# Row statistics of nine norms summed across partitions by one all-ones product, with the inverse root taken by ScalarE

**Profile.** How to read it: one execution, slowest core, us unless ns; L and a number is a source line. 1 busy time by engine, 2 the same in 40 slices (tenths; PEclk the granted TensorE clock), 3 DMA queues, 4 the chain that set the end, 5 groups by cost and what they waited for, 6 DMA issues and landing times.

```text
span 2658.0 us, 34453 instructions
## 1 busy us (share of the span) xinstructions
PE 2546.5 (96%) x12236; PEld 2130.7 (80%) x12236; DVE 1258.6 (47%) x1926; ACT 793.2 (30%) x1686; POOL 1793.7 (67%) x1581
## 2 busy tenths in 40 slices
PE   7789989999999899999999989999999999999998
PEld 5688878888887788888888767888887888788886
DVE  7967755333117743332078865333115445533312
ACT  2247652111006821110046642111005554211101
POOL 7756667666667777666678867666666567666662
PEclk9899999999999999999999999999999999999998
DMA  3210002222221022223221212222221112222222
GB/s 135 84 56 17 17 32 87 95 97 100 95 87 56 33 80 95 96 100 101 95 72 64 72 40 72 95 95 95 97 93 57 64 64 72 73 101 96 95 95 72
DMA packets 58119, 208.65 MB, mean 78 GB/s; under 512 B 6496, under 2 KB 6752, under 8 KB 58016
## 3 DMA queue, kind: packets, MB, share of 16 engines
q1 hardware_dynamic: 57744, 206.88, 22.9%
q10 hardware_dynamic: 272, 0.39, 0.0%
HBM read 205.09 MB, written 2.16 MB: 78 GB/s over the span
## 4 chain that ended last, share of the span: by engine, by line
PE 76%; DVE 12%; POOL 7%; ACT 3%; issue 2%; DMA 1%; SPq 0%; ACTq 0%; DVEq 0%; POOLq 0%
PE PS L803 22%; PE PS L804 22%; PE PS L805 22%; POOL WL L560 3%; DVE BLK L2157 2%; POOL WH L558 1%; PE PS L983 1%; PE PS L836 1%; DVE GTL L2264 1%; DVE NM L2207 1%; DVE RD L2504 1%; PE PS L1182 1%; DMA raw<-stream 1%; DVE PC L2450 1%; ACT GP L1558 1%
## 5 line engine op out<-in xcount | busy, mean ns | idle before, releaser
L560 POOL TENSOR_TENSOR WL<-raw,WH 128x1024 fp32r<-128x1024 f32 x380 | 918.9, 2418 | 31.7
L803 PE MATMUL PS<-HH,WH 128*128 128x512 f32 x2272 | 901.3, 397 | 31.7 <-POOL WL L560 8.7
L805 PE MATMUL PS<-HH,WL 128*128 128x512 f32 x2272 | 891.2, 392 | 0.0
L804 PE MATMUL PS<-HL,WH 128*128 128x512 f32 x2272 | 891.0, 392 | 0.0
L803 PEld LDWEIGHTS PS<-HH,WH 128*128 128x128 f32 x2272 | 430.8, 190 | 135.6 <-issue 18.7
L805 PEld LDWEIGHTS PS<-HH,WL 128*128 128x128 f32 x2272 | 430.2, 189 | 91.5
L804 PEld LDWEIGHTS PS<-HL,WH 128*128 128x128 f32 x2272 | 430.8, 190 | 85.6
L557 POOL TENSOR_TENSOR WH<-raw,SC 128x32 fp32r<-128x32 f32 x380 | 116.6, 307 | 506.6 <-DMA raw<-stream 488.6
L558 POOL TENSOR_SCALAR WH<-raw 128x992 fp32r<-128x992 f32 x380 | 409.2, 1077 | 0.0
L803 PE MATMUL PS<-GH,WH 128*128 (+1 forms) x704 | 273.9, 389 | 0.0
L804 PE MATMUL PS<-GL,WH 128*128 (+1 forms) x704 | 273.9, 389 | 0.0
(11 more groups left out here) (354 smaller groups left out, 3602.6 us busy)
## 6 DMA issues: line engine op xcount, KB each, us to landing
raw<-stream SPq DMA_DIRECT2D x380, 512.0 KB, 3.2
X<-x SPq DMA_DIRECT2D x4, 512.0 KB, 5.0
out<-X SPq DMA_DIRECT2D x8, 256.0 KB, 2.0
PR<-params SPq DMA_DIRECT2D x1, 536.0 KB, 7.1
spare_raw_nsa<-stream SPq DMA_DIRECT2D x1, 512.0 KB, 3.1
spare_raw_swa<-stream SPq DMA_DIRECT2D x1, 512.0 KB, 4.5
spare_raw_diff<-stream SPq DMA_DIRECT2D x1, 512.0 KB, 4.9
spare_raw_fox<-stream SPq DMA_DIRECT2D x1, 512.0 KB, 4.0
```

The lines of the kernel that those rows point to most:

```text
L560: pool.tensor_tensor(WL[:, w], raw[:, w], hi.bitcast(F32), ALU.subtract).then_inc(chunk_split, 1)
L803: pe.matmul(to, h, his[k], start=start and k == 0, stop=False)
L804: pe.matmul(to, h, los[k], start=False, stop=False)
L805: last = pe.matmul(to, l, his[k], start=False, stop=stop and k == n_k - 1)
```

**Timings so far.**

| | before |
|---|---|
| median time | 2652.37 us |
| profiled execution, its time | 2659.84 us |
| its span | 2658.0 us |
| mean granted clock of TensorE | 0.983 |
| TensorE, weight loads | busy 96%, 80% of the span |
| VectorE, ScalarE, GpSimd | busy 47%, 30%, 67% |
| chain that ended last: TensorE, VectorE, GpSimd, ScalarE | 76%, 12%, 7%, 3% |

**Computes.**

```python
def rms_norm(x, gain):
    y = x * lax.rsqrt(jnp.mean(x * x, axis=-1, keepdims=True) + 1e-6)
    return y * gain

def layer_norm(x, g, b):
    mu = x.mean(-1, keepdims=True)
    var = jnp.square(x - mu).mean(-1, keepdims=True)
    return (x - mu) * lax.rsqrt(var + 1e-5) * g + b

def first_block(x, ...):            # DEPTH = 2, RMS norms
    for i in range(2):
        x = x + mixer_i(rms_norm(x, norm_mix[i]))
        x = x + conv_ffn(rms_norm(x, norm_ffn[i]), ...)
    return rms_norm(x, norm_final)

def second_block(h, ...):           # DEPTH = 2, layer norms
    for i in range(2):
        h = layer_norm(ALPHA * h + mixer_i(h), ln1_g[i], ln1_b[i])
        h = layer_norm(ALPHA * h + conv_ffn_2(h, ...), ln2_g[i], ln2_b[i])
    return h
```

**Patch.** The sums over partitions are now taken with the all-ones block ONE_F as the stationary operand and the 512 tokens as columns, so that every partition holds the sum of its token. The row factor is computed on all 512 columns: the logarithm on ScalarE, then exp of minus half of it into the bank PS[3]. The diagonal blocks, the root and the reciprocal on 128 by 4 elements, the four products of one column each and the `keep_busy` calls ahead of the factor are gone. In the layer norms ScalarE squares the mean and stores minus the mean in WK[4], and GpSimd centres tiles 5, 6 and 7.

```diff
+CENTRED_BY_DVE = 5
@@ gpsimd
+            def centre_late(k):
+                if NORMS[k][0] == "ln":
+                    pool.wait_ge(mean_kept, k - 4)
+                    for t in range(CENTRED_BY_DVE, KT):
+                        pool.tensor_tensor(tile(X, t), tile(X, t), WK[:, 4], ALU.add).then_inc(centred_pool, 1)
             def norm_lo(k):
+                centre_late(k)
                 for t in range(1, KT, 2):
...
             split(done, N_CHUNKS)
+            centre_late(8)
@@ tensor, norm(k)
-                if k:
-                    pe.wait_ge(x_updated, KT * (k - 1) + 4)
-                    keep_busy(7, 12)
                 if ln:
                     pe.wait_ge(x_added, (KT - 2) * (k - 4))
                     pe.matmul(PS[:, 2], ONE_F[:], WK[:, 5], start=True, stop=False)
                 pe.wait_ge(added, (KT - 2) * (k + 1))
-                for b in range(QT):
-                    pe.matmul(PS[:, 4 + b, 0:1], WK[:, 4, b * P:(b + 1) * P], ONE_F[:, 0:1], start=True, stop=False)
+                pe.matmul(PS[:, 4], ONE_F[:], WK[:, 4], start=True, stop=False)
                 if ln:
                     pe.wait_ge(x_updated, KT * k)
-                    for b in range(QT):
-                        pe.matmul(PS[:, 1, b:b + 1], WK[:, 5, b * P:(b + 1) * P], ONE_F[:, 0:1], start=True, stop=False)
-                        last = pe.matmul(PS[:, 1, b:b + 1], tile(X, KT - 1, b * P, P), ONE_F[:, 0:1], start=False, stop=True)
-                    last.then_inc(x_summed, 1)
+                    pe.matmul(PS[:, 2], ONE_F[:], tile(X, KT - 1), start=False, stop=True).then_inc(means_ready, 1)
                 pe.wait_ge(squared, KT * (k + 1))
-                for b in range(QT):
-                    last = pe.matmul(PS[:, 4 + b, 0:1], WK[:, 1, b * P:(b + 1) * P], ONE_F[:, 0:1], start=False, stop=True)
-                last.then_inc(summed, 1)
-                if ln:
-                    pe.matmul(PS[:, 2], ONE_F[:], tile(X, KT - 1), start=False, stop=True).then_inc(means_ready, 1)
-                if k:
-                    keep_busy(0, 4 if ln else 6)
-                pe.wait_ge(diag_ready, k + 1)
-                pe.matmul(PS[:, 3], ONE_F[:], WK[:, 5], start=True, stop=True).then_inc(scale_ready, 1)
+                pe.matmul(PS[:, 4], ONE_F[:], WK[:, 1], start=False, stop=True).then_inc(summed, 1)
                 if 0 < k < 8:
                     keep_busy(0, 18 if ln else 12)
@@ scalar, norm(k)
-                act.preload_act_table(ACT.Sqrt)
+                act.preload_act_table(ACT.Ln)
...
-                    act.activation(WK[:, t % 2], tile(X, t), ACT.Square).then_inc(squared, 1)
+                    act.activation(WK[:, t % 2], tile(X, t), ACT.Square, scale=D ** -0.5).then_inc(squared, 1)
                 if kind == "ln":
+                    act.wait_ge(means_ready, k - 4)
+                    act.wait_ge(added, (KT - 2) * (k + 1))
+                    act.activation(WK[:, 0], PS[:, 2], ACT.Square, scale=1.0 / D).then_inc(mean_squared, 1)
+                    act.activation(WK[:, 4], PS[:, 2], ACT.Copy, scale=-1.0 / D).then_inc(mean_kept, 1)
                     act.wait_ge(variances, k - 4)
-                    act.activation(ST[:, 0], ST[:, 3], ACT.Sqrt, bias=SC[:, SC_EPS + 1:SC_EPS + 2]).then_inc(rooted, 1)
+                    act.activation(WK[:, 5], WK[:, 5], ACT.Ln, bias=SC[:, SC_EPS + 1:SC_EPS + 2]).then_inc(logged, 1)
                 else:
                     act.wait_ge(summed, k + 1)
-                    act.activation(ST[:, 0], PS[:, 4:8, 0], ACT.Sqrt, bias=SC[:, SC_EPS:SC_EPS + 1], scale=1.0 / D
-                                   ).then_inc(rooted, 1)
+                    act.activation(WK[:, 5], PS[:, 4], ACT.Ln, bias=SC[:, SC_EPS:SC_EPS + 1]).then_inc(logged, 1)
+                act.wait_ge(logged, k + 1)
+                act.activation(PS[:, 3], WK[:, 5], ACT.Exp, scale=-0.5).then_inc(scale_ready, 1)
@@ vector, norm(k)
                 if kind == "ln":
-                    dve.wait_ge(x_summed, k - 4)
-                    own.link(dve.tensor_scalar(ST[:, 2], PS[:, 1, 0:QT], 1.0 / D, None, ALU.mult))
-                    own.link(dve.tensor_tensor(ST[:, 4], ST[:, 2], ST[:, 2], ALU.mult))
+                    dve.wait_ge(mean_squared, k - 4)
                     dve.wait_ge(summed, k + 1)
-                    own.link(dve.scalar_tensor_tensor(out=ST[:, 3], in0=PS[:, 4:8, 0], scalar=1.0 / D, in1=ST[:, 4],
-                                                      op0=ALU.mult, op1=ALU.subtract))
-                    dve.tensor_scalar(ST[:, 3], ST[:, 3], 0.0, None, ALU.max).then_inc(variances, 1)
-                    dve.wait_ge(means_ready, k - 4)
-                dve.wait_ge(rooted, k + 1)
-                own.link(dve.reciprocal(ST[:, 1], ST[:, 0]))
-                diagonals(WK[:, 5], ST[:, 1]).then_inc(diag_ready, 1)
+                    own.link(dve.scalar_tensor_tensor(out=WK[:, 5], in0=WK[:, 0], scalar=-1.0, in1=PS[:, 4],
+                                                      op0=ALU.mult, op1=ALU.add))
+                    dve.tensor_scalar(WK[:, 5], WK[:, 5], 0.0, None, ALU.max).then_inc(variances, 1)
...
                 if kind == "ln":
+                    dve.wait_ge(mean_kept, k - 4)
                     centre(0)
                     centre(1)
                 dve.wait_ge(scale_ready, k + 1)
...
-                        dve.wait_ge(centred, KT * (k - 5) + t + 1)
+                        if t < CENTRED_BY_DVE:
+                            dve.wait_ge(centred, CENTRED_BY_DVE * (k - 5) + t + 1)
+                        else:
+                            dve.wait_ge(centred_pool, (KT - CENTRED_BY_DVE) * (k - 5) + t - CENTRED_BY_DVE + 1)
                         dve.tensor_tensor(WK[:, t % 4], tile(X, t), PS[:, 3], ALU.mult).then_inc(scaled_x, 1)
-                        if t < KT - 2:
+                        if t + 2 < CENTRED_BY_DVE:
                             centre(t + 2)
```

More of the change, by code:

```diff
@@ L357, in four_layers @@
         x_added = sem("x_added")
-        x_summed = sem("x_summed")
+        mean_squared = sem("mean_squared")
+        mean_kept = sem("mean_kept")
         variances = sem("variances")
         summed = sem("summed")
-        rooted = sem("rooted")
-        diag_ready = sem("diag_ready")
+        logged = sem("logged")
         scale_ready = sem("scale_ready")
@@ L365, in four_layers @@
         centred = sem("centred")
+        centred_pool = sem("centred_pool")
         scaled_x = sem("scaled_x")
```

**Forecast.** TensorE was taken to bound the kernel, waiting at each norm for a serial chain over four engines. Gains of about 7, 8 and 3.9 us plus some 1.5 from centrings made 20, less 5: 2637 us, 8 in 10 within 2628 to 2648.

**Outcome.** About level: a run takes 0.23% less time than it did.

The changed kernel takes 2647.02 us (median of 16 runs, 2643.75 to 2650.90), the kernel before 2652.36 us in the same comparison (16 runs). The ratio is 0.9977, 95% interval 0.9969 to 0.9985: about 6 us faster (0.0023 of 2652), where 15 were forecast. The time lies just inside the stated range of 2628 to 2648 us; the gain is within 0.3%, where a chance of 0.76 had been put on more than that.

What follows compares the result with a forecast made beforehand.

Steps and rivals of the forecast that it cites:

- serial chain between the last square and the first scaling: At each norm TensorE waits for this chain over four engines; only it changes, and norm 0 gains nothing.
- The new chain of an RMS norm: All-ones product 1.02 us, Ln and Exp 0.63 each, table load 1.28: 3.9 against 5.7, about 7 us over four norms.
- The table load between Ln and Exp: ScalarE loads a table for Exp after Ln, 1.28 us, expected in every norm.
- The layer norms: First scaling 6.0 us after the old product start, not 8.7 (last 9.9): gains 2.7 us in three, 3.9 in the last.
- two operations on VectorE: In a layer norm's new chain, between the four all-ones products and Ln: 1.4 us.
- The three centrings on GpSimd: In the last layer norm, centrings moved to GpSimd take some 1.5 us off VectorE's loop.
- the deduction of 5 us: Taken off the gain: next weight products may begin at half clock after 2 to 5 us waits; GpSimd's centrings may slow VectorE.
- the strongest way to the other side: Half clock for some 4 us at each of seven norms plus doubled table loads eats the gain: 2660 us; slower, chance 0.05.
- The sum of 20 us: Total forecast gain of RMS norms (about 7), three layer norms (8) and the last norm, before the 5 us off.
- table loads coming twice: Part of the 2660 us case: ScalarE's table loads in the norms come twice.

**Why the prediction was wrong.**

The forecast was a gain of 20 us from shorter norms, less 5 us for side effects; measured were about 6 us, 2647.02 us in all. The norms are counted 0 to 8: 0 to 4 are RMS norms, 5 to 8 layer norms, and 8 ends the kernel. Fillers are the products of `keep_busy`, which nobody reads. The first and the 49th product are the first and the 49th weight product behind a norm; the 49th serves as a point some 11 to 14 us into the next stage.

**What bounds the kernel, and which norms count.** The prediction put the gain into the serial chain between the last square and the first scaling, and none into norm 0, where GpSimd's splitting of the weights holds the start. Right: in norm 0 the 49th product moved by 0.2 us.

**The new chain of an RMS norm, forecast at 3.9 us.** Right: it took 3.85 us in all four: the all-ones product 1.13, the logarithm 0.69, a table load 1.28, the exponential 0.60 and what lies between. The gains up to the first scaling were 1.0, 2.2, 1.9 and 2.2 us, 7.3 in sum, where 7 were forecast. That sum is partly luck: all four were priced on one old norm, norm 3 with 5.71 us, where the factor's product ran at half clock (2.05 us, against 1.1 at full clock). Norm 1 had no such thing and took 4.85 us; norms 2 and 4 had the product at full clock and took 6.1 and 6.0 us, with diagonal blocks of 1.9 us on VectorE in place of 0.69. The table load between Ln and Exp was read off the old trace, where a later layer loads a table for Exp once Ln has run; it came in all nine norms.

**The layer norms, forecast at 2.7 us each and 3.9 in the last.** Their first scalings came 2.8, 1.9, 1.9 and 3.8 us sooner, the first three 6.6 us in sum where 8 were forecast. In norm 7 it was the old chain that was shorter than the one priced (8.16 us from the last square to the first scaling, against 9.2 in norm 6), while the new one took 6.25 us. In norm 6 it was the new chain: its two operations on VectorE were forecast at 1.4 us and took 2.6. The second of them, the clamp that holds the variance at zero or above, took 1.91 us there beside GpSimd's splitting, 1.33 us in norm 5 beside a centring on GpSimd, 0.67 and 1.05 us in norms 7 and 8, and 0.43 us with GpSimd free. The Trainium skill, "SBUF — State Buffer", section "Who interferes with whom", has VectorE in its two-port modes (which `tensor_scalar`, the clamp's operation, can enter) and GpSimd share a pair of ports that one instruction holds to its end. The trace agrees: in all four layer norms the clamp ended 0.28 to 0.29 us after the GpSimd instruction that was running when it began.

**The three centrings on GpSimd (the mean taken off tiles 5, 6 and 7), forecast to save 1.5 us in the last norm.** Mis-sized: from its first scaling to its last VectorE took 1.8 us less, but the end of the kernel followed the first scaling only 0.96 us sooner (10.90 against 11.86 us), and the factor came 0.63 us later beside them. With all eight centrings on VectorE the last norm ended only 0.33 us later. That kernel took 2646.01 us, ratio 0.9969 with an interval of 0.9960 to 0.9979, no different from the change's 0.9977 (0.9969 to 0.9985).

**The step that failed: the deduction of 5 us for the clock and for GpSimd's slowing of VectorE.** The sum of 20 us before it held: by the first product behind norms 1 to 7, and by the end behind norm 8, 19 us had been gained. The prediction saw that the fillers would run out while TensorE still waits, and named the half clock as the strongest way to the other side; in the forecast it priced it at less than half of what it cost. TensorE's half clock at the start of the stage behind each of the seven norms is the main cause of the measured outcome. By the first product norms 1 to 7 had gained 14.3 us; by the 49th, 2.5 us: 11.8 us were lost in between. Behind 2.9 us of idle time in an RMS norm and 5.5 to 6.7 us in a layer norm, the granted clock of TensorE was 0.50 during 3.4 to 5.5 us of the first weight products, where the kernel before had 1.00. With the fillers lengthened to reach the first product (27 and 51 in place of 12 and 18), and nothing else changed, the clock was 1.00 in all seven norms, their 49th products started 12.5 us sooner in sum and the kernel took 2637.88 us, ratio 0.9937 (0.9920 to 0.9953), against 0.9977 for the change, each beside its own runs of the kernel before: 10.6 us (0.0040 of 2652; 6 to 15 by the two intervals). That is the size of the loss. That this kernel took the 2637 us that had been forecast is a coincidence: the clock costs it nothing, so it stands against the sum of 20 us without the deduction, and gained 17 (12 to 21) of them. In the other direction, the kernel before with the fillers behind the factor taken out took 2664.75 us, ratio 1.0038 (1.0024 to 1.0052), 10 us lost with the clock at 0.50 behind idle stretches of 2.3 and 4.5 us. GpSimd's centrings, which the 5 us were to cover as well, held up the 49th product by 0.8 us in norm 5 and the factor by 0.6 us in norm 8, and by nothing that shows in norms 6 and 7.

The prediction's own way to the other side had the size: half clock for 4 us at seven norms is 2 us of products each, 14 us, which off 20 leaves 6 us, the gain that was measured. Its other half, table loads coming twice, did not happen (one per norm), and only with it did the sum reach 2660 us.

The size could have been read off the old rows. The factor's product took 2.05 us at half clock, and in three norms of that profile (3, 5 and 6) the clock stood at 0.50 for 3.4 us at a time, ahead of the first weight product, where in norm 3 it made the factor's product 0.9 us longer; 3.4 us at half speed is 1.7 us of products lost, an estimate of 12 us for seven norms. A deduction of 5 us amounts to three such norms; it came in all seven.

**What to carry to other kernels.**

Work that keeps TensorE's clock up has to last until the next real product. When a change shortens or reorders the chain that TensorE waits for, count again where the fillers end: here they kept their number, moved in front of the factor's computation, and left an idle stretch of 3 to 7 us before the next real product, behind which 12 of the 14 us gained were lost again. Look at the clock column and the number of products in the first stretch after the wait, since the busy share is the same at either clock. And judge a step by a point some way into the next stage, not by when that stage starts: here the first product came as early as forecast or nearly so, and the 49th did not.

**What the runs showed of the hardware that was not expected.**

- Behind an idle stretch of 2.3 to 2.9 us the half clock came in most norms but not in all: behind 2.32 us in norm 3 of the kernel before without its fillers, and behind 2.86 us in norm 1 of the changed kernel with the centrings on VectorE, the clock stayed at 1.00, while norms with the same stretch in the same profiles fell to 0.50.
- In the RMS norms of the changed kernel the fall came after the idle stretch and not in it: in norm 4 TensorE was idle from 1336.43 to 1339.30, the clock was still 1.00 then, and the products from 1339.5 on ran at 0.50 for 3.4 us. In norms 1 and 2 the first products had run at 1.00 for 1.3 and 1.5 us before it fell.
- One clamp of 128 by 512 elements on VectorE took between 0.43 and 1.91 us, by what GpSimd did beside it. In the changed kernel and in the two made from it the clamp began beside a running GpSimd instruction ten times, and each time it ended 0.28 to 0.29 us after that instruction, whatever had been left of it; the two times that GpSimd was free it took 0.43 us.
